# Expert values of two of five token tiles: gathered row by row, or as a dense sum over the streamed table

**Trace summary.** The page is one execution under the profiler, slowest core; times in us unless marked ns, Lnnn a source line. Parts: engine busy times, 40 slices in busy tenths (PEclk is TensorE's granted clock), DMA queues, the critical chain, the costliest instruction groups (busy, mean ns, idle before and its releaser), DMA issues.

```text
span 2095.3 us, 19020 instructions
## 1 busy us (share of the span) xinstructions
PE 1310.3 (63%) x6151; PEld 721.0 (34%) x6151; DVE 1178.0 (56%) x3221; ACT 318.0 (15%) x795; POOL 1280.0 (61%) x1192
## 2 busy tenths in 40 slices
PE   7999998778899978767556454233324554333243
PEld 6767886544455544444322222000001111000000
DVE  3222139757666656557799999644444444444430
ACT  2234011212232321102112111000000000000000
POOL 0000006667766767657777777777777777777764
PEclk9799999879899889889788777565566777555557
DMA  5132438889999989999999999899999999999997
GB/s 195 61 117 90 148 139 307 300 311 379 406 335 350 361 328 411 392 391 383 410 377 374 341 354 353 326 398 377 373 383 376 398 391 374 378 386 376 380 374 251
DMA packets 183522, 689.08 MB, mean 329 GB/s; under 512 B 21472, under 2 KB 22624, under 8 KB 177920
## 3 DMA queue, kind: packets, MB, share of 16 engines
q0 software_dynamic: 165888, 604.05, 76.1%
q1 hardware_dynamic: 15168, 81.23, 10.4%
q10 hardware_dynamic: 2368, 2.58, 0.3%
HBM read 682.84 MB, written 5.00 MB: 328 GB/s over the span
## 4 chain that ended last, share of the span: by engine, by line
POOL 34%; PE 23%; DVE 19%; issue 13%; DMA 9%; ACT 1%; POOLq 0%; ACTq 0%; SPq 0%; DVEq 0%
POOL v_ring L639 18%; POOL u_ring L629 16%; DVE u_ring L1401 7%; DMA v_ring<-in_peer_v,idx_v 5%; PE bank L687 4%; PE bank L752 4%; PE summed L907 3%; DMA u_ring<-in_peer_u,idx_u 3%; PE bank L757 2%; PE bank L778 1%; PE bank L879 1%; PE bank L766 1%; PE bank L857 1%; PE bank L854 1%; PE bank L867 1%
## 5 line engine op out<-in xcount | busy, mean ns | idle before, releaser
L907 PE MATMUL summed<-v_ring,spread 128*32 128x512 f32 x2304 | 471.2, 881 | 653.8 <-DMA v_ring<-in_peer_v,idx_v 653.8
L639 POOL DMA_INDIRECT v_ring<-in_peer_v,idx_v x576 | 652.5, 1133 | 259.9 <-issue 163.5
L629 POOL DMA_INDIRECT u_ring<-in_peer_u,idx_u x576 | 614.6, 1067 | 224.9 <-issue 151.8
L1401 DVE SCALAR_TENSOR_TENSOR u_ring<-u_ring,kk 128x1024 f32<-128x1024 f32 x320 | 389.4, 1224 | 368.7 <-DMA u_ring<-in_peer_u,idx_u 368.7
L907 PEld LDWEIGHTS summed<-v_ring,spread 128*32 128x32 f32 x2304 | 97.2, 141 | 944.6 <-issue 944.2
L1401 DVE SCALAR_TENSOR_TENSOR u_ring<-u_ring,h_A 128x1024 f32<-128x1024 f32 x256 | 306.6, 1218 | 43.7 <-DMA u_ring<-in_peer_u,idx_u 43.6
L619 POOL CAST idx_u<-experts 128x16 uint32<-128x16 f32 x36 | 12.9, 357 | 313.4 <-DVE gates L1394 313.3
L687 PE MATMUL bank<-w_ring,hT_B 128*128 128x256 f32 (+1 forms) x432 | 114.5, 426 | 12.7 <-DMA w_ring<-in_w_proj 4.8
L1104 ACT ACTIVATE dots_sb<-dots_sb 128x16 f32<-128x16 f32 x36 | 7.8, 216 | 677.3 <-DVE u_ring L1401 677.2
L687 PEld LDWEIGHTS bank<-w_ring,hT_B 128*128 128x128 f32 (+1 forms) x432 | 82.5, 196 | 39.3 <-issue 15.7
L752 PE MATMUL bank<-hT_B,w_ring 128*128 128x320 f32 x256 | 82.3, 480 | 11.3 <-DMA w_ring<-in_w_merge 11.3
(11 more groups left out here) (185 smaller groups left out, 1575.4 us busy)
## 6 DMA issues: line engine op xcount, KB each, us to landing
w_ring<-in_w_merge SPq DMA_DIRECT2D x32, 768.0 KB, 6.1
w_ring<-in_w_proj SPq DMA_DIRECT2D x18, 1024.0 KB, 5.6
w_ring<-in_w_pq SPq DMA_DIRECT2D x14, 1024.0 KB, 8.4
u_ring<-in_peer_u,idx_u POOLq DMA_INDIRECT x576, 6.5
v_ring<-in_peer_v,idx_v POOLq DMA_INDIRECT x576, 6.5
w_ring<-in_w_out SPq DMA_DIRECT2D x6, 1024.0 KB, 5.7
v_ring<-in_x_prompt SPq DMA_DIRECT2D x4, 512.0 KB, 4.9
qx<-in_x_prompt SPq DMA_DIRECT2D x4, 512.0 KB, 7.3
```

The lines of the kernel that those rows point to most:

```text
L629: nc.gpsimd.indirect_dma_start(u_ring[:, i % RING, :], None, peer_u, bass.IndirectOffsetOnAxis(idx_u[:, g % 2, j:j + 1], 0)).then_inc(u_la ...
L639: nc.gpsimd.indirect_dma_start(v_ring[:, i % RING, :], None, peer_v, bass.IndirectOffsetOnAxis(idx_v[:, n % 2, j:j + 1], 0)).then_inc(v_la ...
L907: mm = nc.tensor.matmul(summed[sums_of(t)][half][low:low + 32, :], spread[:, P * i + 32 * c:P * i + 32 * c + 32], v_ring[:, (4 * q + c) % ...
L1401: nc.vector.scalar_tensor_tensor(u, u, 1.0, group_h(g), ALU.mult, ALU.mult, accum_out=dots_sb[:, g % 2, j:j + 1]).then_inc(u_free, 1)
```

**Old kernel.**

- time, median of 3: 2097.31 us (2091.89 to 2100.18)
- profiled execution: 2097.07 us, span 2095.3 us
- busy: PE, DVE, ACT, POOL: 1310.3, 1178.0, 318.0, 1280.0 us
- DMA: 689.08 MB, mean 329 GB/s
- gathers: 165888 packets, 604.05 MB, 76.1% of 16 engines' span

**Task.**

```python
expert = ...      # (n, 128) indices, 8 heads x 16
gate = ...        # (n, 128) softmax of the best 16 scores of each head
a = jnp.einsum('nd,ned->ne', xb, jnp.take(u, eb, axis=0))
act = jax.nn.gelu(a, approximate=False) * gb
return jnp.einsum('ne,ned->nd', act, jnp.take(v, eb, axis=0))
```

**Modification.** The v sums of tiles 1 and 2 are no longer gathered. Once their dots are done, TensorE turns their experts and activations so that the 128 pairs of a token lie on the partitions. Per token, an outer product of two one-hot matrices (high and low 7 bits of the expert's index, the second one times the activation) gives that token's activation for every expert, in two halves of the low part (s). A build job does 8 tokens: three VectorE operations, 8 matmuls, one copy by ScalarE; there are 64. The result lies in a dense matrix over the storage of the front stage, whose buffers are now cut from one tensor. The v table is then streamed in 128 chunks of 512 KB by the SyncE queue into four slots taken from the u ring (which keeps four from step 384 on), 4 matmuls on each chunk. The v gathers of tile 0 are spread over the early steps, one in 2.5; those of tiles 4 and 3 begin at step 418, one a step. The queries and selections of part B are placed at fixed steps, one selection in ten steps, from step 223 to step 423. Builds, chunks and evictions are spread from step 386 to step 597 by their planned costs. The PSUM of the gathered sums loses its double buffering to the dense sums.

```diff
+DENSE = (1, 2)
+JOB = 8
+HALF2 = NSUB // 2
+JOBS = 2 * P // JOB
+PAIRS = HALF2 // 2
+STREAM = 4
...
+V_UNITS = [n for n in range(UNITS) if tile_of_unit(n) not in DENSE]
+V_SLOTS = len(V_UNITS) * UNIT
+V_EARLY = UNIT * len([n for n in V_UNITS if n * UNIT < LATE])
+COLLECTED = [t for t in (0, 4, 3)]
+def v_units_of_tile(t):
+    return [k for k, n in enumerate(V_UNITS) if tile_of_unit(n) == t]
+def v_tick(i):
+    return LEAD + int(SPACING * i) if i < V_EARLY else LATE + LEAD + i - V_EARLY
+TICKS = v_tick(V_SLOTS - 1) + 8
+U_SLOT = [i % RING if i < LATE else i % (RING - STREAM) for i in range(GATHERS)]
+U_FORMER = [max([j for j in range(max(i - 2 * RING, 0), i) if U_SLOT[j] == U_SLOT[i]], default=None)
+            for i in range(GATHERS)]
+def u_uses(slot, before):
+    return U_SLOT[:before].count(slot)
...
+def selection_ticks_b():
+    out, first = [], (GROUPS_A - 3) * GROUP + 15
     for h in range(HEADS):
-        new = [GROUPS_A + h, GROUPS_LAST + h] + ([GROUPS_SAMPLE + h // 2] if h % 2 else [])
-        ahead[new[0]] = [(("query", "B", h, p), KC * TOKENS["B"] * 4 / 2400) for p in range(2)]
-        groups += new
-    cost = SELECT_COST
-    out = ahead[groups[0]] + [(("score", groups[0]), cost)]
-    for g, following in zip(groups, groups[1:] + [None]):
-        out += [(("halves", g), cost)] + ahead.get(following, []) + [(("sums", g), cost)]
-        if following:
-            out.append((("score", following), cost))
-        if group_place(g)[0] == 3 and group_place(g)[1] % 2 == 0:
-            out.append((("even", group_place(g)[1] // 2), cost))
-        out += [(("places", g), cost), (("weights", g), cost)]
+        g, tick = GROUPS_A + h, first + 10 * h
+        out += [(tick, ("query", "B", h, 0)), (tick + 1, ("query", "B", h, 1)), (tick + 2, ("score", g)),
+                (tick + 4, ("halves", g)), (tick + 5, ("score", GROUPS_LAST + h)), (tick + 6, ("sums", g)),
+                (tick + 7, ("even", h // 2) if h % 2 == 0 else ("score", GROUPS_SAMPLE + h // 2)),
+                (tick + 8, ("places", g)), (tick + 9, ("weights", g))]
+    for n, g in enumerate(list(range(GROUPS_SAMPLE, GROUPS))):
+        tick = first + 10 * HEADS + 10 * n
+        out += [(tick + 2 * j, (kind, g)) for j, kind in enumerate(("halves", "sums", "places", "weights"))]
     return out
+def dense_items():
+    out = [(("turned", k, i), 0.5) for k in range(2) for i in range(2)]
+    for s in range(2):
+        out += [(("build", s, b), 2.2) for b in range(JOBS)]
+        for p in (2 * s, 2 * s + 1):
+            out += [(("dense", p, c), 3.5) for c in range(PAIRS)] + [(("evict", p), 0.0)]
+    return out + [(("norm", 12), 0.0), (("norm", 13), 0.0)]
...
+    for tick, item in selection_ticks_b():
+        at(tick).append(item)
+    for k in range(len(V_UNITS)):
+        at(v_tick(UNIT * k) - 12).append(("places_t", k))
+        at(v_tick(UNIT * k)).insert(0, ("spread", k))
+    tick, end, budget, work = LATE + 2, TICKS - 20, 0.0, dense_items()
+    rate = sum(cost for _, cost in work) / (end - tick)
+    for item, cost in work:
+        while budget <= 0:
+            tick, budget = tick + 1, budget + rate
+        at(tick).append(item)
+        budget -= cost
     for k, t in enumerate(COLLECTED):
-        tick = tick_of_sum(units_of_tile(t)[-1], 7)
-        at(tick + 1).insert(0, ("collect", t))
-        at(tick + 2).insert(0, ("norm", 10 + k))
+        last = v_tick(UNIT * (v_units_of_tile(t)[-1] + 1) - 1)
+        assert k != 1 or last + 2 < tick
+        at(last + 1).insert(0, ("collect", t))
+        at(last + 2).insert(0, ("norm", {0: 10, 4: 11, 3: 14}[t]))
...
+        dense_w = front_sb[:, 0:HALF2 * 256].rearrange("p (i n) -> p i n", i=HALF2)
+        built = front_sb[:, HALF2 * 256:HALF2 * 256 + 3072].rearrange("p (r n) -> p r n", r=2)
+        one_a = built[:, :, 0:JOB * P].rearrange("p r (t n) -> p r t n", t=JOB)
+        one_b = built[:, :, JOB * P:JOB * (P + HALF2)].rearrange("p r (t n) -> p r t n", t=JOB)
...
-        summed = [[ctx.enter_context(nc.psum_tensor(f"summed{a}{b}", [P, 512], F32)) for b in range(2)]
-                  for a in range(2)]
+        summed = [ctx.enter_context(nc.psum_tensor(f"summed{b}", [P, 512], F32)) for b in range(2)]
+        dense_sum = [ctx.enter_context(nc.psum_tensor(f"dense_sum{b}", [P, 512], F32)) for b in range(2)]
...
+            experts_v = peer_v.rearrange("(p j) d -> p j d", j=NSUB)
+            for c in range(4 * PAIRS):
+                p, pair = divmod(c, PAIRS)
+                if c < STREAM:
+                    sp.wait_ge(u_free, LATE - STREAM + c + 1)
+                else:
+                    sp.wait_ge(stream_free, c - STREAM + 1)
+                j, d = HALF2 * (p // 2) + 2 * pair, 512 * (p % 2)
+                sp.dma_start(stream_slot(c), experts_v[:, j:j + 2, d:d + 512]).then_inc(stream_landed[c % STREAM], 16)
...
-            for tick in range(GATHERS + LEAD):
+            for tick in range(TICKS):
                 if tick < GATHERS:
                     gather_u(tick)
-                if tick >= LEAD:
-                    gather_v(tick - LEAD)
+                for i in v_at.get(tick, ()):
+                    gather_v(i)
...
+                elif kind == "build":
+                    _, s, b = item
+                    pe.wait_ge(onehots_ready, JOBS * s + b + 1)
+                    ps = take_bank(item)
+                    for t in range(JOB):
+                        mm = nc.tensor.matmul(ps[:, HALF2 * t:HALF2 * t + HALF2], one_a[:, b % 2, t, :],
+                                              one_b[:, b % 2, t, :], start=True, stop=True)
+                    done(mm, item)
+                elif kind == "dense":
+                    _, p, pair = item
+                    c = PAIRS * p + pair
+                    if pair == 0:
+                        used(pe, ("build", p // 2, JOBS - 1))
+                    pe.wait_ge(stream_landed[c % STREAM], 16 * (c // STREAM + 1))
+                    for j in range(2):
+                        for k in range(2):
+                            if p and pair == 0 and j == 0:
+                                pe.wait_ge(dense_collected, 2 * p - 1 + k)
+                            mm = nc.tensor.matmul(dense_sum[k][:], dense_w[:, 2 * pair + j, P * k:P * k + P],
+                                                  stream_slot(c)[:, j, :], start=(pair == 0 and j == 0),
+                                                  stop=(pair == PAIRS - 1 and j == 1))
+                    mm.then_inc(stream_free, 1)
...
+                elif kind == "build":
+                    _, s, b = item
+                    full(act, item)
+                    if b == 0 and s:
+                        act.wait_ge(stream_free, 2 * PAIRS)
+                    src = bank_of(item)[:].rearrange("p (t i) -> p i t", t=JOB)
+                    copy_out(item, dense_w[:, :, JOB * b:JOB * b + JOB], src)
...
+                    _, s, b = item
+                    m, r, cols = JOBS * s + b, b % 2, slice(JOB * b, JOB * b + JOB)
+                    if m == 0:
+                        dve.wait_ge(iota_loaded, 16)
+                    if m >= 2:
+                        full(dve, ("build",) + divmod(m - 2, JOBS))
+                    used(dve, ("turned", 2 * b // JOBS, 1))
+                    behind(chain[0])
+                    def spread_out(a, n):
+                        return a.unsqueeze(2).broadcast_to([P, JOB, n])
+                    def counted(low, n):
+                        return iota_n[:, low:low + n].unsqueeze(1).broadcast_to([P, JOB, n])
+                    n = step(nc.vector.tensor_tensor(one_b[:, r, :, :], counted(HALF2 * s, HALF2),
+                                                     spread_out(e_turned[:, 1, cols], HALF2), ALU.is_equal))
+                    step(nc.vector.tensor_tensor(one_a[:, r, :, :], counted(0, P),
+                                                 spread_out(e_turned[:, 0, cols], P), ALU.is_equal))
+                    behind(n)
+                    nc.vector.tensor_tensor(one_b[:, r, :, :], one_b[:, r, :, :],
+                                            spread_out(a_turned[:, cols], HALF2), ALU.mult).then_inc(onehots_ready, 1)
+                elif kind == "evict":
+                    p = item[1]
+                    dve.wait_ge(stream_free, PAIRS * (p + 1))
+                    for k, t in enumerate(DENSE):
+                        o = x_of(t)[:, 512 * (p % 2):512 * (p % 2) + 512]
+                        nc.vector.tensor_tensor(o, o, dense_sum[k][:], ALU.add).then_inc(dense_collected, 1)
```

More of the change, by code:

```diff
@@ L252, in plan @@
     rest = front_items("B")
-    rest += selection_items_b()
     slots = {}
@@ L293, in jobs_of @@
         return [item + (0,), item + (1,)]
-    if kind in ("query0", "proj", "forget", "tr", "gate", "wout", "query", "even", "score", "places_t", "spread"):
+    if kind in ("query0", "proj", "forget", "tr", "gate", "wout", "query", "even", "score", "places_t", "spread",
+                "turned", "build"):
```

(93 more changed lines are left out.)

109 lines of the change are left out of this document (57 added, 52 removed).

**Outcome.** New time over old: 1.0474, so slower.

The changed kernel takes 2196.07 us (median of 10 runs, 2187.83 to 2200.09) against 2097.56 us for the kernel before (10 runs): a ratio of 1.0474, 95% interval 1.0446 to 1.0501, so it is slower by 98.5 us. The forecast was 2125 us. The direction was right and the time lies inside the range, but the loss is more than three times the 28 us forecast.

A forecast was written before the change was run, and what follows sets the result against it. Bound stage by stage: TensorE and transfers share the limit before about 1000 us, then DMA. 2097 us - 200 saved early + 255 added late = 2152, less some 25 for overlap: 2125 us, range 2030 to 2200.

The forecast's parts named there:

- The direction: Whole kernel: slower than the kernel before, chance 0.60, against 0.32 faster and 0.08 same.
- an overlap at the borders of the stages: Where one stage meets the next: work overlaps, an estimated 25 us taken off the sum of 2152 us.
- the stretch before: Kernel before the change, from step 384 to the end: about 615 us.
- Before step 384 about 200 us are saved: Steps up to 384: 1.4 gathers a step instead of 2, steps shorter from 560 us on, about 200 us saved together.
- A chunk costs TensorE 3.8 us, 486 us in all: Streamed table on TensorE: four 512-column matmuls a chunk, each near 0.95 us, 128 chunks.
- The two chunk stages take about 600 us: After step 384, beside the builds: 160 steps at about 3.75 us, 600 us.
- The builds take about 255 us: 64 build jobs at 2.6 us of VectorE each, beside the dots: about 255 us while the stream stands still.
- A short end: End of the changed kernel, after the 160 steps: short, given no size of its own in the prediction.
- The sum by rows: Total before the deduction for overlap: 2097 - 200 + 255 = 2152 us.
- The rival forecast of 1980 us: Front stage at 2.25 us a step, builds and stream overlapping, last stretch 770 us by its DMA; chance of faster 0.32.
- the stretch after: Changed kernel from step 384 to the end: about 870 us, 255 more than before.

**Why the loss was three times the forecast.**

**Main cause of the slowdown.** The change removes 256 of 1152 gathers from early steps, and adds a dense sum to late ones that costs more. With the whole dense part left out, the kernel takes 1874 us: 223 us are gained by fewer gathers and the new spacing. Putting the dense part on top costs 322 us and ends at 2196 us. Of these, 167 us are the 64 build jobs with their preparation (with these alone left out: 2029 us), and 155 us the streamed table with its matmuls. Each of the two kernels was timed once, so the shares are good to some 20 us.

**The steps that failed.** The forecast took 25 us off for an overlap at the borders of the stages, and there was none. It made the builds 35 us too short, and what lies before the first and behind the last stage 36 us too short. The chunk stages, 34 us too long in the forecast, hid one of these. The remaining 19 us are a slip in the length of the stretch before.

**Point by point.**

- *Before step 384 about 200 us are saved.* Right: dot 384 starts 209 us earlier. The causes also hold: from 560 to 800 us TensorE is busy for 212 of 240 us, and from 1000 to 1200 us VectorE for 188 of 200, while DMA falls below full (0.83 and 0.94). From 560 to 1000 us a step takes 2.7 us (forecast 2.6), and from there to step 384 it takes 2.1 us (forecast 2.35). The forecast's 2.65 us for a step of two gathers was read from a count that holds GpSimd's small casts too: by the u gathers alone, 109 from 1400 to 1700 us of the kernel before, it is 2.75 us.
- *A chunk costs TensorE 3.8 us, 486 us in all.* A little high. Twenty-four records take 10.50 us, and a chunk is eight, so 3.5 us; 1024 records are 455 us. The gathered sums take most of the other 97 us of TensorE's time in the chunk stages, against 90 in the forecast.
- *The two chunk stages take about 600 us.* They take 566 us, 291 and 275. That TensorE and DMA bind together was in the sum only as two similar numbers. The runs show it: half of the matmuls gone saves 31 us, half of the streamed bytes 19 us, both together 115 us.
- *The builds take about 255 us.* This term was too small: 151 and 134 us, with gaps 290 us. VectorE's 2.6 us a job was exact (1218 + 688 + 682 ns). What was left out differs by stage. In the first, VectorE is busy for 124 of 151 us: 32 jobs are 83 us and 27 dots 35 us, and selections are still in it. Most of its other time is waiting for ScalarE's part of them; for a build's matmuls it waited 1.3 us. TensorE waited 51 us for one-hot matrices. From the view of waits (us in total, times, longest):

```profile
PE bank L909 <- DVE front L1424: 50.6, 12, 13.4
DVE small L1570 <- ACT best_e L1233: 15.0, 3, 5.7
DVE weights_sb L1592 <- ACT dots_sb L1238: 4.8, 1, 4.8
```

TensorE stood close behind as a second limit. A job is 16 recorded weight loads and matmuls; at the granted 0.50 of this stage (1.2 GHz) they take 3.5 us in a row, 111 us for 32 jobs. In the second stage, with two buffers of one-hot matrices, each engine did wait for the other: TensorE 22 us for VectorE, VectorE 13 us for TensorE. With VectorE's operations taken away, the stages took 124 and 85 us, and 76 us were saved in all.
- *A short end.* I gave 15 us to what is not stages. Before the first build lie 19 us of remaining dots and selections, and after the last chunk 32 us of v gathers, sums and normalization: 51 us.
- *Overlap at the borders gives 25 us back.* This is the step that failed most plainly: no row stood behind it. The sum by rows was 2152 us, 44 us short; the deduction widened that to 71 us. The profile shows no overlap: a chunk can't start before its half of the matrix is complete, the second half can't be built before the first is used up, and no matmul on a chunk lies in either build stage. The SyncE queue, which carries the stream, moved nothing between 1309 and 1460 us and 0.6 MB of 30 between 1756 and 1890 us. The DMA share of the builds is 0.28 and 0.65. The rival forecast of 1980 us needed such an overlap too, of builds and stream.

**The account.** Forecast: 200 saved, 255 added, 25 given back, a loss of 30 us, rounded to 28 in the time of 2125 us. Measured: 209 saved and 311 added, a loss of 102 us in the profiled spans. The 72 us between are: overlap 25, builds 35, start and end 36, and 19 because the stretch before was 596 us and not 615 (I had placed its start by a gather's issue and not by its dot), less 34 for the chunk stages and 9 for the early steps. So the added time differs by 56 us, of which 37 are the stretch after, 907 us and not 870. That these 37 are so few is in part luck: terms too small by 71 us met one too large by 34.

The loss was a difference of two terms of 200 and 300 us. An error of a tenth in either is the whole forecast, which is why the direction held and the size did not.

**The clock.** In the build stages the mean granted clock is 0.50 (the lower level, 1.2 GHz) and 0.63 (a mix of both levels), in the chunk stages 0.99 (2.4 GHz). Before the first build stage TensorE had been busy for 8 of 90 us, before the second it came out of a chunk stage. This agrees with the Trainium skill, "TensorE: Matmul & The Clock Gate", section "What's actually happening", which says that the slow state is the default and that activity lifts it. It isn't the whole story of this kernel: with the one-hot operations left out, TensorE was busy for 111 of 124 us in the first build stage, 44.6 of them without a gap, and still had 0.50, while the second stage, which began behind a chunk stage at 0.99, kept 0.90. Matmuls on chunks did lift the clock: with the builds left out, they began at 1295 us, after 72 us without work for TensorE, and from 1300 to 1310 us the clock was 1.00. Why builds did not is open. A build without VectorE's share took 3.5 us at the first clock and 2.0 us at the second.

**The transfers.** The stages with a DMA share of 1.00 or more ran at 382 to 400 GB/s. The Trainium skill, "DMA: Bandwidth & Descriptors", section "Specifications", gives about 358 GB/s as the limit of HBM for one core, half of what a stack gives to two, and 435 GB/s as the ceiling of the fabric. This kernel runs on one core, and the trace is above the first figure and below the second, so the measured 382 to 400 GB/s is what to calculate with here. The stream's packets are about half as long as the gathers' (67 MB came with 34960 more packets on its queue, 1.9 KB each; the gathers' queue has 3.6 KB in the mean); beside the gathers neither shows as a loss of rate, 387 GB/s in the first chunk stage against 382 of two gathers.

**What stays open.** Whether the builds could have been made cheap by placing each one among steps of gathers, before the chunks, was not tried: the matrix uses memory of the front stage. Nor is it known what would lift the clock of the first build stage.

**What to carry to other kernels.**

Price the stage that a change fills, not the kernel's total: 67 MB fewer did not help, since the bytes left an early stage with other limits and the work arrived in a stage that already ran at DMA 1.00. Where a producer (here one-hot matrices) must be complete before its consumer starts, write its time as a stage of its own, with the work of every engine in it and at the clock that is granted there (here 0.50 and 0.63), and with no overlap that no row shows. When two limits stand within a few per cent of each other, single cuts show almost nothing (31 us with half of the dense matmuls left out, 19 us with half of the streamed bytes) and only cutting both shows the size (115 us).

**What was not expected of the hardware.**

The gathered sums use 32 columns of the array per matmul, on four strips for a full tile and on two for the half-filled tile 4. Sixteen records of a full tile took 1.92 us at clock 1.00, those of tile 4 took 3.63 us at the same clock, and in the kernel before four-strip sums took 3.64 us where the clock was 0.50 (1571 to 1576 us). Three rows of the changed kernel's timeline (start, us) show a sum of tile 4, and the sum of a full tile behind its neighbour; the fourth is a full tile's sum in the kernel before:

```profile
1501.80 3.63 PE L1030 MATMUL summed<-v_ring,spread 128*32 128x512 f32 x16
2097.55 2.31 PE L923 MATMUL dense_sum<-u_ring,front 128*128 128x512 f32 x5
2099.79 1.92 PE L1030 MATMUL summed<-v_ring,spread 128*32 128x512 f32 x16
...
1571.64 3.64 PE L907 MATMUL summed<-v_ring,spread 128*32 128x512 f32 x16 [7.95 <-DMA v_ring<-in_peer_v,idx_v]
```

So half as many strips cost as much as half the clock.

The clock was the other surprise: with VectorE's one-hot operations left out, the same 16 records of a build took 3.5 us in the first build stage at 0.50 and mostly 2.0 us in the second at 0.90, and TensorE's busy share of its stage (111 of 124 us against 80 of 85) would not have told which of the two it gets.
